# A decoder trunk with expert retrieval: block 0 and block 1 as groups of their own, fewer row slots, scores issued ahead of weight chunks

## What was changed

Block 0 and block 1 become groups of their own, so that the trunk's weights are streamed three times. The slots taken from x go, those from the keys and values come later, and TensorE's share of the 16 v rows is 9, 9, 11 and 8 by block. The product of the query chunk is issued behind the first scores of the head before it, with hooks between, and the sum of the gates is inverted later.

```diff
-GROUPS = ((0, 1), (2, 3))
+GROUPS = ((0,), (1,), (2, 3))
...
 ROWS = 17
-X_UNTIL = 300
-KV_FROM = 296
-XKV_FROM = 500
+KV_FROM = 404
+XKV_FROM = 512
...
-PE_SHARE = (11,11,11,11,11,11,11,8,8,8,8,8,8,8,8,11,11,11,11,11,11,11,11,11,8,8,8,8,8,8,8,8)
+PE_SHARE = (9,9,9,9,9,9,9,9,9,9,9,9,9,9,9,9,11,11,11,11,11,11,11,11,8,8,8,8,8,8,8,8)
...
-    out += [(("x", b), 0, X_UNTIL) for b in GROUPS[-1]]
...
                 for h in range(PH + 1):
-                    if h < PH:
-                        columns_product(g, "pq", h, blocks, ("pq", g), "f_t")
-                        if h == 0:
+                    if h == 0:
+                        columns_product(g, "pq", 0, blocks, ("pq", g), "f_t")
+                        hook(g)
+                        continue
+                    for i in range(2):
+                        pe.wait_ge(*tile(("pq", g), h - 1, i).free)
+                    for j, b in enumerate(blocks):
+                        tl = open_tile(("ps", h - 1, b))
...
+                        ins.then_inc(tl.full[0], 1)
+                        hook(g)
+                        if j == 0:
+                            if h < PH:
+                                columns_product(g, "pq", h, blocks, ("pq", g), "f_t", lambda: hook(g))
+                            else:
+                                hook(g)
                             hook(g)
...
                 elif step == TOPK:
+                    dve.wait_ge(soft_ready.sem, head + 1)
+                    link(nc.vector.reciprocal(gate_scale[:, head:head + 1], gate_sum[:, head:head + 1]))
                     dve.wait_ge(gelu_ready, head + 1)
...
-                dve.wait_ge(soft_ready.sem, b * PH + h + 1)
-                link(nc.vector.reciprocal(gate_scale[:, b * PH + h:b * PH + h + 1],
-                                          gate_sum[:, b * PH + h:b * PH + h + 1]))
```

More of the change, by code:

```diff
@@ L425, in build_trunk @@
         split = sb("split", [P, 2, TOPK], U32)
-        spaces = {"row": rows, "x": h_sb, "kv": kv_space, "xkv": xkv_space}
+        spaces = {"row": rows, "kv": kv_space, "xkv": xkv_space}
         ring = [spaces[name][:, k, :] for (name, k), *_ in row_spaces()]
@@ L444, in build_trunk @@
         x_in = [sem(f"x_in{b}") for b in range(NBLK)]
-        x_again = {b: sem(f"x_again{b}") for b in GROUPS[-1]}
         w_in_slot = [sem(f"w_in_slot{s}") for s in range(W_SLOTS)]
@@ L596, in rows_product, with columns_product @@
                 release(g, kind, n, tl)
-            def columns_product(g, kind, n, blocks, tag, src):
+            def columns_product(g, kind, n, blocks, tag, src, between=None):
                 w = weights(g, kind, n)
@@ L609, in columns_product @@
                     ins.then_inc(tl.full[0], 1)
+                    if between and i == 0:
+                        between()
                 release(g, kind, n, tl)
@@ L817, in _ @@
                 for h in range(PH + 1):
-                    if h < PH:
-                        columns_product(g, "pq", h, blocks, ("pq", g), "f_t")
-                        if h == 0:
-                            hook(g)
[L822 to L833, removed]
+                    if h == 0:
[6 more added lines that the diff above has]
+                        tl = open_tile(("ps", h - 1, b))
+                        for i in range(2):
+                            ins = pe.matmul(tl.ap[:, i * KEYS:(i + 1) * KEYS],
+                                            xq_t[:, (h - 1) % 2, i, j * P:(j + 1) * P], sk[:, i, :],
+                                            start=True, stop=True)
+                        ins.then_inc(tl.full[0], 1)
[5 more added lines that the diff above has]
+                                hook(g)
+                            hook(g)
             for _ in range(PH * (len(GROUPS[-1]) - 1)):
@@ L1153, in _, with empty_queries @@
                 hook(g)
-                for h in range(PH + 1):
-                    if h < PH:
[L1156 to L1162, removed]
+                def empty_queries(h, i):
+                    tl = tile(("pq", g), h, i)
+                    act.wait_ge(*tl.full)
+                    empty(tl, xq_t[:, h % 2, i, 0:nb * P], tl.ap[:, 0:nb * P])
+                for i in range(2):
+                    empty_queries(0, i)
+                hook(g)
+                for h in range(1, PH + 1):
+                    hook(g)
+                    if h < PH:
+                        empty_queries(h, 0)
+                    gates(h - 1, blocks[0])
+                    hook(g)
+                    if h < PH:
+                        empty_queries(h, 1)
+                    for _ in range(nb):
                         hook(g)
-                        gates(h - 1, blocks[0])
-                        for _ in range(nb + 1):
-                            hook(g)
             for _ in range(PH * (len(GROUPS[-1]) - 1)):
@@ L1245, in add_product @@
                         dve.wait_ge(*tl.full)
-                        if tag == "wo" and c == 0 and b in GROUPS[-1]:
-                            dve.wait_ge(x_again[b], 16)
                         hb = h_sb[:, b, c * CW:(c + 1) * CW]
@@ L1342, in choose_pairs @@
                 pairs = cand.rearrange("p a b -> p (a b)")
+                if b * PH + h:
+                    dve.wait_ge(soft_ready.sem, b * PH + h)
                 link(nc.vector.max(best[:, 0:8], pairs))
@@ L1570, in slot_free @@
                     row_used(before)
-                elif name == "x":
-                    pool.wait_ge(normed.sem, norm_no[("mix", k)] + 1)
                 elif name == "kv":
@@ L1576, in slot_free @@
                     pool.wait_ge(x_out.sem, nth(XH - 1, GROUPS[-1][-1], XH))
-            def reload_x(b):
-                row_used(LAST_ROW[SPACE_NO[("x", b)]])
-                pool.dma_start(h_sb[:, b, :], t["x"][0, b * P:(b + 1) * P, :]).then_inc(x_again[b], 16)
             def gathers(head):
@@ L1587, in gathers @@
                         s = slot_of(head, row)
-                        for b in GROUPS[-1]:
-                            if head * 2 * TOPK + row == X_UNTIL + 8 + 3 * (b - GROUPS[-1][0]):
-                                reload_x(b)
                         slot_free(head, row)
```

## The computation

```python
def peer_ffn(a, w_pq, sub_keys, u_experts, v_experts):
    ...
    q = (t @ w_pq).reshape(T, PEER_HEADS, 2, PEER_DKEY // 2)          # 8 heads, 2 x 128
    s = jnp.einsum('thpd,pkd->thpk', q, sub_keys).astype(jnp.float32)   # 128 keys each
    top_s, top_i = lax.top_k(s, PEER_TOPK)                               # 16
    cand = top_s[:, :, 0, :, None] + top_s[:, :, 1, None, :]
    best_s, best_c = lax.top_k(cand.reshape(T, PEER_HEADS, PEER_TOPK * PEER_TOPK), PEER_TOPK)
    ...
    expert = i1 * PEER_KEYS + i2                                         # 16384 experts
    gate = jax.nn.softmax(best_s, axis=-1)
    ...
        u = u_experts[eb]
        act = jax.nn.gelu(jnp.einsum('thkd,td->thk', u, tb).astype(jnp.float32), approximate=False)
        w = (gb * act).astype(tb.dtype)
        return jnp.einsum('thk,thkd->td', w, v_experts[eb])
...
    for l in range(DEPTH):
        a = rmsnorm(h, g_mix[l])
        h = h + hybrid_mixer(...)            # causal latent attention || chunkwise retention
        a = rmsnorm(h, g_xattn[l])
        h = h + memory_cross_attention(a, rmsnorm(mem, g_mem[l]), w_xq[l], w_xkv[l], w_xo[l])
        a = rmsnorm(h, g_ffn[l])
        h = h + peer_ffn(a, w_pq[l], sub_keys[l], u_experts[l], v_experts[l])
    return rmsnorm(h, g_final)
```

## Baseline

| | before |
|---|---|
| median of three runs | 1874.5 us |
| the profiled execution | 1873.32 us |
| its span | 1870.2 us |
| PE busy | 1299.2 us (69%) |
| DVE busy | 1306.0 us (70%) |
| ACT busy | 400.4 us (21%) |
| POOL busy | 1005.8 us (54%) |
| DMA moved | 623.10 MB, mean 333 GB/s |
| of it by the indirect queue | 537.99 MB |

### Its profile

One profiled execution on the slowest core, in us unless ns is written; L12 is line 12 of the kernel. 1 busy time (PEld: TensorE's weight loads), 2 busy tenths in 40 slices (PEclk: granted clock), 3 DMA queues, 4 the chain that ended last, 5 costly groups with the idle time before them and its releaser, 6 DMA issues.

```text
span 1870.2 us, 16659 instructions
## 1 busy us (share of the span) xinstructions
PE 1299.2 (69%) x4534; PEld 837.4 (45%) x4534; DVE 1306.0 (70%) x2774; ACT 400.4 (21%) x1029; POOL 1005.8 (54%) x1030
## 2 busy tenths in 40 slices
PE   7799899946667768798688897477565554454433
PEld 6588677824335334466455565243332222121111
DVE  1112312388888887777777777789779998977776
ACT  4422212211112423322213212112111121010201
POOL 0000000077654656766666774667767777777774
PEclk9799899978878878899899998797787777777777
DMA  6142332399987989999999999899989999999997
GB/s 210 51 145 104 119 113 70 134 376 420 384 290 264 347 339 362 419 389 413 420 421 420 420 420 404 334 378 419 419 339 380 403 404 401 410 420 420 420 420 305
DMA packets 166284, 623.10 MB, mean 333 GB/s; under 512 B 23216, under 2 KB 23472, under 8 KB 157232
## 3 DMA queue, kind: packets, MB, share of 16 engines
q0 software_dynamic: 147744, 537.99, 72.4%
q1 hardware_dynamic: 18448, 84.06, 11.9%
HBM read 619.88 MB, written 2.10 MB: 333 GB/s over the span
## 4 chain that ended last, share of the span: by engine, by line
PE 40%; DVE 40%; DMA 6%; issue 6%; POOL 4%; ACT 4%; POOLq 0%; DVEq 0%; ACTq 0%
DVE rows L1260 15%; PE psum L529 13%; PE psum L593 7%; PE psum L607 6%; PE psum L730 5%; DVE kv_space L1260 4%; DVE h_sb L1275 4%; DMA rows<-in_u_experts,expert 3%; POOL rows L1593 3%; PE psum L558 2%; PE psum L623 2%; DVE xkv_space L1260 2%; PE psum L632 1%; DVE psum L1275 1%; DMA kv_space<-in_v_experts,expert 1%
## 5 line engine op out<-in xcount | busy, mean ns | idle before, releaser
L1593 POOL DMA_INDIRECT rows<-in_u_experts,expert x371 | 374.8, 1010 | 568.9 <-DVE expert L1365 383.1
L529 PE MATMUL psum<-rows,diag 128*128 128x512 f32 x876 | 436.2, 648 | 243.1 <-ACT diag L946 191.9
L1260 DVE CUSTOM_DVE_ANT_0 rows<-rows,psum 128x1024 f32<-128x1024 f32 x371 | 434.1, 1218 | 12.9 <-DMA rows<-in_u_experts,expert 9.0
L1593 POOL DMA_INDIRECT rows<-in_v_experts,expert x371 | 352.0, 949 | 148.6 <-issue 85.7
L529 PEld LDWEIGHTS psum<-rows,diag 128*128 128x128 f32 x876 | 177.2, 209 | 474.8 <-issue 237.7
L607 PE MATMUL psum<-a_t,w_ring 128*128 128x256 f32 x768 | 175.5, 389 | 4.5 <-DVE a_t L1223 4.5
L607 PEld LDWEIGHTS psum<-a_t,w_ring 128*128 128x128 f32 x768 | 149.9, 196 | 29.9 <-issue 9.6
L529 PE MATMUL psum<-kv_space,diag 128*128 128x512 f32 x196 | 99.5, 655 | 75.5 <-ACT diag L946 51.9
L593 PE MATMUL psum<-w_ring,a_t 128*128 128x256 f32 (+1 forms) x704 | 150.5, 375 | 0.9 <-DVE a_t L1223 0.6
L1275 DVE SCALAR_TENSOR_TENSOR h_sb<-rows,pick_w,h_sb 128x1024 f32<-128x1024 f32 x110 | 141.3, 1285 | 4.7 <-DMA rows<-in_v_experts,expert 0.3
L593 PEld LDWEIGHTS psum<-w_ring,a_t 128*128 128x128 f32 x704 | 131.5, 192 | 21.3 <-issue 5.1
(11 more groups left out here) (166 smaller groups left out, 1594.0 us busy)
## 6 DMA issues: line engine op xcount, KB each, us to landing
w_ring<-in_w SPq DMA_DIRECT2D x70, 1024.0 KB, 7.6
rows<-in_u_experts,expert POOLq DMA_INDIRECT x371, 7.1
rows<-in_v_experts,expert POOLq DMA_INDIRECT x371, 8.2
w_ring<-in_w SPq DMA_DIRECT2D x4, 576.0 KB, 3.6
h_sb<-in_x SPq DMA_DIRECT2D x4, 512.0 KB, 5.9
out<-h_sb SPq DMA_DIRECT2D x4, 512.0 KB, 6.8
kv_space<-in_u_experts,expert POOLq DMA_INDIRECT x89, 9.8
kv_space<-in_v_experts,expert POOLq DMA_INDIRECT x83, 7.6
```

What stands on the lines that cost most here:

```text
L529: ins = pe.matmul(banks[SUM_BANK + i][:, :], diag[:, (turn_no - 1) % DIAGS, :], ring[s][:, i * 512:(i + 1) * 512], start=start, stop=stop)
L1260: nc.vector.tensor_tensor_reduce(out=ring[s], in0=ring[s], in1=t_psum, scale=1.0, scalar=0.0, op0=ALU.mult, op1=ALU.add, accum_out=dots[:, ...
L1593: nc.gpsimd.indirect_dma_start(ring[s], None, table[0], bass.IndirectOffsetOnAxis(ap=expert[:, head, k:k + 1], axis=0)).then_inc(row_in[s] ...
```

## Expected

It took TensorE's opening chain, then the DMA engines' rate for expert rows, as the bounds. Gathers starting at 240 us plus 1578 us for 612 MB at 388 GB/s gave 1818 us, range 1765 to 1870.

## Measured

The kernel now needs 3.7% more time.

The changed kernel takes 1942.4 us (1940.2 to 1947.6) against 1874.0 us: 1.037 times the time before, 95% interval 1.0348 to 1.0393. The profiled execution has a span of 1941.6 us.

What follows compares the result with a forecast made beforehand.

Steps and rivals of the forecast that it cites:

- The opening: TensorE's chain before the first expert rows: block 0 alone makes it about 135 us shorter, so gathers start at 240 us.
- The per-block products: In the opening, two products of 128 matmuls fall from 28 to 14 us each; query projections halve their columns.
- The extra weights: One more pass over the trunk's weights adds about 33 MB of transfers, counted against the shorter opening.
- The rate: After gathers start, 612 MB move at the earlier average of 388 GB/s, taking 1578 us; 420 GB/s was not expected.
- The named risk: Trunk of blocks 2 and 3 beside eight heads: VectorE work adds up, phase 545 us not 480, whole 1885; slower 0.15.
- The parts called small: TensorE's changed share and moved scores matter little; VectorE gets eight more v rows, about 10 us over the whole span.
- The slots and the drained ring: Reasons against 420 GB/s: 17 early slots instead of 19, and one more block boundary where the ring drains; neither priced separately.

## Looking back

### Why the prediction was wrong

**The main cause.** Splitting blocks 0 and 1 into groups of their own costs 87 us: with the pair put back and all the rest of the change kept, the kernel took 1855.2 us, with the split 1942.4. The trunk of blocks 2 and 3 now has only block 1's eight heads to run beside, two of them already spent while its experts are chosen. In that stretch, from there to the first gather of blocks 2 and 3 and 453 us long, TensorE is busy for 398 us and sets the pace, and the DMA engines move 288 GB/s. With the pair, the same trunk ran beside twelve heads' rows, for 610 us, at 380 GB/s; the granted clock was 0.90 in both, so it is not what differs. That TensorE sets it was shown by taking work away: 73 us less of TensorE's trunk products shortened this stretch by 56 us, with all bytes still moved, and 43 us less of its products with v rows by 32 us; 52 us less of VectorE's dot products shortened it by only 15 us, and two row slots fewer left it at 452 us.

**The account.** Against the kernel with the pair, by the traces: the opening, up to the first gather, is 119 us shorter (372 to 253). Choosing experts takes 130 and 111 us for two single blocks instead of 189 us for the pair, 52 us more. Block 1's trunk is a stretch of its own, 313 us. The trunk of blocks 2 and 3 gets 157 us shorter (610 to 453), the rest 2 us. The sum is 87 us longer. Six heads no longer run beside the trunk of blocks 2 and 3; each takes 26 us off it ((610 - 453) / 6), while its rows need 40 us of transfers at 420 GB/s. Work was taken from a stretch in which it was nearly hidden. TensorE's pace is shown for that trunk alone. While experts are chosen VectorE is busy for nine tenths of the time, and the halved dot products made the two choices 14 and 12 us shorter; block 1's trunk became 8 to 12 us shorter by lightened work of either engine and 17 us by lighter weights, so no single engine sets it.

**The opening, nearly right.** The prediction let the gathers begin at 240 us, about 135 us earlier; they begin at 252.9, 124 us earlier. The per-block products did halve: the two largest products take 15.5 and 14.1 us instead of 27.9 and 27.8, the query chunk of the cross-attention 3.7 instead of 6.9.

**The extra weights, right in size, nearly harmless as transfers.** Some 33 MB were forecast and 33 MB came (656.45 against 623.10 MB). At the prediction's 388 GB/s, 25 MB are 64 us; loading a quarter of each chunk for block 1, some 25 MB less, brought only 16 us, all in the stretch of block 0's heads.

**The rate, the step that failed.** The prediction carried the mean rate of before, 388 GB/s, over to the 612 MB after the first gather, and made it 1578 us. The bytes were right, 612 MB summed over the stretches after the first gather; the mean came out at 363 GB/s, over 1689 us. Those 111 us, with 13 us of a later start, are the whole miss of 124 us. A mean rate belongs to a mix of trunk and heads, and the change alters the mix: two trunks, of one block and of two, now each run beside eight heads. Beside block 1's trunk the rate is 384 GB/s, near the old mean; beside the trunk of blocks 2 and 3 it is 288. By the prediction's own 480 us for the phase from block 1's first gather to the next block's, 83 of the 111 us lie in that phase: it took 563. As for the limit, 421 GB/s was the most read over 100 us in the profile after. The Trainium skill puts the ceiling of the SBUF ports that a core's 16 DMA engines write through at 435 GB/s (DMA: Bandwidth & Descriptors, "Where 436 GB/s comes from"). The trace is in keeping with that, as its 421 GB/s stay below; it does not show where the ceiling lies.

**The named risk, right in kind, wrong in odds and engine.** The prediction told that the trunk of blocks 2 and 3 would have too few heads to hide behind, made its phase 545 us instead of 480 and the whole 1885 us, and gave slower 15%. That phase took 563 us, 18 more than priced; the whole came out 57 us above its 1885, the other 39 us from the later start (13) and from the phases of block 0 and of blocks 2 and 3 together (443 and 682 us, 26 more than it had left for them). It named VectorE as the engine on which trunk and steps add up; in that trunk the halved dot products show most of VectorE's time hidden, while three quarters of the time taken from TensorE came off.

**The parts called small.** The prediction held the shift of TensorE's share and the moved scores to be small and named about 10 us of added work on VectorE. With the pair put back, these parts and the changed slots together brought 19 us; which of them is not shown. Without them the split would have cost more than the 68 us that show against the kernel before.

**The slots and the drained ring.** Fewer slots in the early stretch were named as a cost. With the pair put back and 17 slots in place of 19, the heads of blocks 0 and 1 took 799 us against 797 before, and 15 slots instead of 17 in the changed kernel cost 4 us, within the spread of its runs. The further boundary was there: GpSimd stands idle for 16.8 and 39.8 us where block 1 and block 2 begin, against 26.0 us at the one boundary of the kernel with the pair, 31 us more. These waits lie inside the stretches above and are not added to them.

### What to carry to other kernels

An average transfer rate does not pass over to a restructured schedule: work out each new stage by its own limit, here TensorE's trunk products plus its v rows against the bytes that can be moved beside them. Starting the long stream earlier helps only as far as it stays fed; a dependency that shrinks the stock of ready work (eight heads instead of sixteen) can starve it later by more than was gained. A busy share that the profile models is tested best by taking a known amount of work from one engine at a time and comparing the same stretch. The answer holds for that stretch only: here TensorE set one trunk, VectorE the choices of experts, and the stretch between answered to both engines and to bytes.

### What the runs showed of the hardware

Where nothing holds it up, GpSimd issues a gather of 128 rows of 4 KB every 1.24 us (0.94 us and 0.30 us of issue, as at 1217.52 and 1218.77 us in the changed kernel). For 524,288 bytes that is some 422 GB/s, and in the last full stretches, without weights, the DMA engines move 420 GB/s:

```profile
1700.00:1800.00 100.00, 46.20 (x85) 17.63 (x86) 74.76 (x104) 8.27 (x30) 75.45 (x81) 0.72 1.03 420
1800.00:1900.00 100.00, 39.43 (x76) 14.32 (x76) 76.87 (x109) 12.41 (x31) 75.91 (x80) 0.76 1.03 420
```

At 1.24 us each, the 161 gathers of these 200 us fill 200 us of GpSimd's issue. So two limits nearly meet there: by this estimate even faster transfers would not carry this stream much further. From 520 to 620 us, with weights beside the gathers, the total was 421 GB/s with 62 gathers in 100 us, some 77 us of issue, so there GpSimd's issue was not what limited it.

VectorE's dot product with one operand in PSUM took 1217 ns for 1024 columns and 685 ns for 512, so by these two sizes 1.04 ns a column and about 150 ns apart from them.
